# A decoder block with routed experts: f32 router logits by token, four reorderings of dense stages, and seven earlier expert loads

## The chip, the core and the metric

The kernel runs on one core of a Trainium2 chip. The metric is device time in microseconds, from the start of the program to its end. The core has five engines, each with its own instruction stream: TensorE (PE, with its weight loads as PEld), VectorE (DVE), ScalarE (ACT), GpSimd (POOL) and SyncE (SP), which here only issues DMAs. They meet through semaphores. 16 DMA engines move the data.

## What is computed

Two blocks in sequence on 256 tokens of width 1024, in f32. The second one ends in cross attention to a memory and a mixture of experts:

```python
h = h + memory_cross_attention(rms_norm_2(h, norm_xattn[i]), rms_norm_2(mem, norm_mem[i]), w_xq[i], w_xkv[i], w_xo[i])
h = h + hierarchical_moe(rms_norm_2(h, norm_moe[i]), ...)
```

The first block has sparse attention (compressed, selected and windowed keys) and retention with rotated queries and keys; their outputs go through `w_nsa_o` and `w_ret_o` and are merged. The second has a state-space branch (SSD), latent attention, cross attention with four heads, and the router: four group logits pick one of four groups, 8 expert logits of that group give the two best experts, and each token is the weighted sum of two of 32 experts (1024 to 256 to 1024).

## The kernel before, in words

**Dense stages.** Each weight matrix is cut into units of at most 128 x 2048 elements (4 slices of 128 rows by 512 columns); `unit_plan` lists the 112 units in the order in which all engines take them. SP loads unit n into one of three buffers `raw` (L511 to L519), ScalarE rounds it to `whi` (L584, `hi_upto`), POOL makes the rest `wlo = raw - whi` (L562; for the first 21 units VectorE does half), and TensorE does three fp32r matmuls per slice: hi times hi, hi times lo, lo times hi. `whi` and `wlo` have three buffers too: the whi of unit n waits until unit n - 3 is used up on TensorE (semaphore `weights_used`), and SP loads raw n when the wlo of unit n - 3 is made (`lo_ready`). In `tm` units (L2000 to L2002) the activations are stationary and 512 weight columns move; in `fm` units (L2053 to L2055) the weights are stationary and 256 tokens move. Activations come as `xhi` and `xlo`: transposed on TensorE, copied by ScalarE (`hi_parts`, L597), subtracted by VectorE (`lo_parts`, L1065 and L1067).

**Order.** Every engine's program is written out by hand, so TensorE's order and ScalarE's order of `hi_upto` calls between other work are both fixed. `bank_plan` deals the eight PSUM banks to jobs in three pools: G (banks 0 to 3, dense results), W (4 to 6, attention) and O (bank 7, attention outputs).

**Places that the change touches.** In the sparse-attention loop (16 steps u) VectorE scales weights and copies transposed ones (`pTn`, L1073); at u = 1, 4, 8 and 12 it also rotates a quarter of the retention queries and keys (`rotate`, L1077 to L1083). After retention TensorE does `ya0`, waits for the gated output (`xn`, L1367), transposes it (L2103), then `ya1`, `yb0`; ScalarE makes the xhi of that output, two squares of the memory, and then the whi of `yb0` part 1. At the end of SSD TensorE does `ys0` parts 0 and 1, the transposes of the last group (`y_transposed(3)`, L2433), then `ys0` parts 2, 3 and `ys1`. Then `wp0`, `wp1`; `xk1`, `xv0` (keys and values of the memory), transposes of h (L2092), `xv1`, `xq0`; then four cross-attention heads (scores L2502, transposes L2510, outputs L2521) with the two parts of `xq1` and the first parts of `xo0`, `xo1` among them; `pair_ends` does the last halves of `xo0`, `xo1`, tile by tile.

**Router and experts.** x is transposed (L2552), split into xhi and xlo with the gain, multiplied with the router's 36 columns (L2561 to L2563), copied (`lgt`), transposed back (L2570) and scaled by the row's root and biased (L1759). `first_of` (L1765 to L1776) finds the largest of a row and its first place, with a wait after each operation; it is called for the group and the two experts. Meanwhile TensorE splits xn into three bf16 parts (`rest`, L2583 and L2584), with extra matmuls (`keep_clock`, L2576) between. The mask `msum` (L1795) leads over counts (L2614) to `pick`, and `gather` (L2608) builds the rows of a pair of experts. Then 24 pairs follow: 16 with the experts' weights, 8 for overflow, whose loads move data only where an expert has too many tokens. Each pair uses six ring loads (gate, up and down for two experts). The ring has 18 places of 8 KB per partition; SP issues load n (L536, L544) when its place is free: five places lie apart, the others in what the dense stages held.

```python
if 5 <= n < 8:
    sp.wait_ge(lo_ready, NU - 7 + n)
if n == 8:
    sp.wait_ge(weights_used, NU - 1)
if n == 14:
    sp.wait_ge(weights_used, NU)
if n >= NRING:
    held, which_part, _ = RING[n - NRING]
    sp.wait_ge(sem(("first_used", "gu_full", "y_full")[which_part]), held + 1)
```

Of the kernel before, what the change touches and what calls it, by code (L numbers as in the profile page):

```python
# [21 lines left out]
P, TT, S, DM = 128, 2, 256, 1024  # L22
UW = 2048
NRAW, NSPL = 3, 3
# [29 lines left out]
def unit_plan():  # L54
# [59 lines left out]
    for i in range(2):  # L114
        add(f"xv{i}", "w_xkv_2", 1024, r(1024 + 512 * i, 1536 + 512 * i))
    for i in range(2):
        add(f"xq{i}", "w_xq_2", 1024, r(512 * i, 512 * i + 512))
# [23 lines left out]
def bank_plan(units):  # L141
# [45 lines left out]
    for n in ("wp0", "wp1", "xk1", "xv0"):  # L187
        gemm(n)
    G += [("h", j) for j in range(4)]
    for n in ("xv1", "xq0", "xq1", "xo0", "xo1"):  # L190
        gemm(n)
    G += [("m", j) for j in range(4)]
    gemm("rt", [("rt", 0)])
# [30 lines left out]
    O += [("xO", h) for h in range(4)]  # L224
    W += [("rtt", 0), ("ds", 0), ("cn", 0), ("od", 0), ("pT", 0), ("ws", 0)]
# [17 lines left out]
def program(nc, x_d, mem_d, pos_d, cst_d, sml_d, dec_d, npost_d, nfin_d, w_d, ew_d, out_d):  # L243
# [15 lines left out]
    with ctx:  # L259
# [142 lines left out]

        rtl = small("rtl", [P, 8, TT * 36])
        lgt = at("lgt", a[0], [36, S])
# [9 lines left out]
        mval = at("mval", a[0] + 2 * KB, [P, NOVER, NEXP])  # L414
        nfin = small("nfin", [P, DM])
# [23 lines left out]
        slots = [early + 8 * KB * i for i in range(5)]  # L439
        slots += [base + 8 * KB * i for i in (1, 2, 0)]  # L440
        slots += [base + 8 * KB * i for i in (4, 7, 5, 8)] + [base + 80 * KB, base + 96 * KB]
# [56 lines left out]
        def _(sp):  # L498
# [14 lines left out]
            with sp.Fori(NSHARE // NRAW + 1, NU // NRAW) as i:  # L513
# [3 lines left out]
            for n in range(NU // NRAW * NRAW, NU):  # L517
                sp.wait_ge(lo_ready, n + 1 - NRAW)
                sp.dma_start(raw[:, n % NRAW, :], w_d[n]).then_inc(raw_loaded[n % NRAW], 16)  # L519

            sp.wait_ge(weights_used, UNIT["wp1"][-1] + 1)
            for n, (j, part, u) in enumerate(RING):
                kind, k = PAIRS[j]
                k = 2 * k + u
                if 5 <= n < 8:
                    sp.wait_ge(lo_ready, NU - 7 + n)
                if n == 8:
# [7 lines left out]
                if kind == "e":  # L535
                    sp.dma_start(dst, ew_d[3 * k + part]).then_inc(ring_loaded[n % NRING], 16)  # L536
                    continue
# [6 lines left out]
                sp.dma_start(dst, ew_d[bass.ds(which * 3 + part, 1), :, :].rearrange("u p n -> (u p) n"), cond=more > 0).then_inc(ring_loaded[n % NRING], 16)  # L544

# [9 lines left out]
        def _(pool):  # L555
# [9 lines left out]
            for n in range(NU):  # L565
                lo(n, WIDTH[n] // 2 if n < NSHARE else WIDTH[n])

# [5 lines left out]
        def _(act):  # L573
# [312 lines left out]
            hi_upto(UNIT["ys0"][1] + 2)  # L886
# [11 lines left out]
            hi_upto(UNIT["xk1"][1] + 2)  # L898
            for j in range(2):
                copy(("xk1", j), kx[:, 4 + 2 * j:6 + 2 * j, :].rearrange("p c s -> p (c s)"))  # L900
            hi_upto(UNIT["xv0"][1] + 2)
            hi_parts("h", 8, 0, D("g_xa"))
            hi_upto(UNIT["xv1"][1] + 2)
# [10 lines left out]
            def cross_hi(h):  # L914
                wait_full(act, ("xO", h))
                act.activation(xhi[:, 8 + 2 * h:10 + 2 * h, :], pj(("xO", h))[:, :].rearrange("p (c s) -> p c s", s=S), ACT.Copy).then_inc(sem("xhi_ready"), 1)

            query_copies(0)
            cross_exps(0)
            hi_upto(UNIT["xq1"][0] + 2)  # L920
            copy(("xT", 0), pxT[:, 0, :])
            cross_exps(1)
            query_copies(1)
            cross_hi(0)
            copy(("xT", 1), pxT[:, 1, :])
            cross_exps(2)
            cross_hi(1)
# [17 lines left out]

            act.activation(negid[:, :], ident, ACT.Copy, scale=-1.0)
# [59 lines left out]
        def _(dve):  # L1006
# [300 lines left out]
            for u in range(16):  # L1307
# [9 lines left out]
                if u in (1, 4, 8, 12):  # L1317
                    n = (1, 4, 8, 12).index(u)
# [390 lines left out]
            for t in range(TT):  # L1709
                copy(("xv1", t), vx[:, t, 512:1024])  # L1710
# [12 lines left out]
            def cross_lo(h):  # L1723
                hi_seen[0] += 1
                dve.wait_ge(sem("xhi_ready"), hi_seen[0])
                release(v.tensor_tensor(xlo[:, 8 + 2 * h:10 + 2 * h, :], pj(("xO", h))[:, :].rearrange("p (c s) -> p c s", s=S),
                                        xhi[:, 8 + 2 * h:10 + 2 * h, :].bitcast(f32), ALU.subtract), ("xO", h))
# [3 lines left out]
            cross_lo(0)  # L1731
            cross_weights(2)
            cross_lo(1)
            cross_weights(3)
            cross_lo(2)
# [13 lines left out]
            lo_parts("m", 8, 0, D("g_moe"))  # L1749
# [5 lines left out]
            copy(("rt", 0), lgt[:, :], rows=slice(0, 36), cols=slice(0, S))  # L1755
# [7 lines left out]
            def first_of(src, w, mx, out):  # L1763
# [5 lines left out]
                do(v.tensor_scalar(out, out, -1000.0, 1000.0, ALU.mult, ALU.add))  # L1769
                sync()  # L1770
# [1048 lines left out]
```

## Time and profile before

| | |
|---|---|
| median of 3 runs | 1019.95 us (1018.63 to 1020.64) |
| profiled execution | 1022.26 us, span 1020.5 us |
| TensorE matmul busy | 969.5 us (95%) |
| VectorE, ScalarE, POOL busy | 575.0, 429.3, 518.2 us |
| DMA | 230.23 MB, mean 226 GB/s |

The span is the part of the profiled execution between its first and last recorded instruction. A matmul's recorded duration contains the filling of the array, so matmuls in sequence overlap, and their pace is read from the distance of their starts or from a count in a stretch. An f32 matmul that isn't a transpose has two records. An idle time is put down to what ended it. The rows that the prediction uses stand below, behind the change.

### The profile page before, as it was taken

What the parts mean: (1) busy time and instruction counts of PE and PEld (TensorE: products, weight loads), DVE (VectorE), ACT (ScalarE), POOL (GpSimd) and SP (SyncE); (2) the same over time, 40 slices, a digit from 0 to 9 for tenths busy, and PEclk for the clock granted to TensorE, in tenths of its full rate; (3) what the DMA queues carried; (4) which work ended last, traced back from release to release, by engine and by line L of the source; (5) the groups of instructions that cost most, each with busy time, mean ns of one, the idle gap of its engine ahead of it and who ended that gap; (6) DMA issues with size and microseconds to landing.
All of it is one profiled execution on the core that took longest, in us unless ns stands there. A gap on an engine that the chain in (4) does not pass through costs nothing.

```text
span 1020.5 us, 19349 instructions
## 1 busy us (share of the span) xinstructions
PE 969.5 (95%) x7741; PEld 798.2 (78%) x7742; DVE 575.0 (56%) x1393; ACT 429.3 (42%) x657; POOL 518.2 (51%) x403
## 2 busy tenths in 40 slices
PE   5999999999999999999999999999998999999985
PEld 4878979989989999999978899887975555555542
DVE  7876578576564746764349983232126654554542
ACT  5464345425454755655445453344433211112212
POOL 4558554466886977667677459888640000000000
PEclk9999999999999999999999999999999999999998
DMA  7656533244565643343343235754478999999993
GB/s 286 224 211 223 171 118 125 104 148 163 198 256 186 222 178 139 127 163 110 139 165 124 83 125 179 271 190 167 163 288 320 406 399 420 419 419 419 421 420 136
DMA packets 33063, 230.23 MB, mean 226 GB/s; under 512 B 3792, under 2 KB 3920, under 8 KB 5840
## 3 DMA queue, kind: packets, MB, share of 16 engines
q1 hardware_dynamic: 31248, 220.88, 57.0%
q10 hardware_dynamic: 1728, 8.13, 2.2%
q8 instruction: 62, 1.02, 0.4%
q14 instruction: 25, 0.20, 0.1%
HBM read 275.66 MB, written 3.67 MB: 274 GB/s over the span
## 4 chain that ended last, share of the span: by engine, by line
PE 68%; DVE 10%; DMA 2%; ACT 2%; POOL 1%; issue 1%; ACTq 0%; DVEq 0%; SPq 0%
PE ps L2053 9%; PE ps L2055 8%; PE ps L2054 8%; PE ps L2668 8%; PE ps L2000 5%; PE ps L2002 4%; PE ps L2001 4%; PE ps L2680 4%; PE ps L2608 3%; DMA ring<-in_experts 2%; PE ps L2696 2%; POOL wlo L562 1%; PE ps L2133 1%; PE ps L2118 1%; PE ps L2123 1%
## 5 line engine op out<-in xcount | busy, mean ns | idle before, releaser
L562 POOL TENSOR_TENSOR wlo<-raw,whi 128x512 fp32r<-128x512 f32 (+1 forms) x398 | 517.8, 1335 | 248.7 <-ACT whi L584 248.6
L584 ACT ACTIVATE whi<-raw 128x2048 fp32r<-128x2048 f32 (+4 forms) x112 | 207.8, 1857 | 134.8 <-PE ps L2002 71.5
L2053 PE MATMUL ps<-xhi,whi 128*128 128x256 f32 x896 | 260.5, 291 | 0.6 <-POOL wlo L562 0.5
L2055 PE MATMUL ps<-xlo,whi 128*128 128x256 f32 x896 | 254.0, 284 | 0.0
L2054 PE MATMUL ps<-xhi,wlo 128*128 128x256 f32 x896 | 254.0, 283 | 0.0
L2053 PEld LDWEIGHTS ps<-xhi,whi 128*128 128x128 f32 x896 | 172.3, 192 | 3.2 <-issue 1.6
L2054 PEld LDWEIGHTS ps<-xhi,wlo 128*128 128x128 f32 x896 | 172.3, 192 | 1.4 <-issue 1.0
L2055 PEld LDWEIGHTS ps<-xlo,whi 128*128 128x128 f32 x896 | 172.2, 192 | 0.0
L2000 PE MATMUL ps<-whi,xhi 128*128 128x512 f32 (+3 forms) x330 | 129.1, 391 | 3.4 <-POOL wlo L562 1.4
L2002 PE MATMUL ps<-whi,xlo 128*128 128x512 f32 (+3 forms) x330 | 125.5, 380 | 0.0
L2001 PE MATMUL ps<-wlo,xhi 128*128 128x512 f32 (+3 forms) x330 | 125.2, 380 | 0.0
L2668 PE MATMUL ps<-ring,xw 128*32 128x256 f32 x1536 | 89.1, 384 | 2.4 <-DMA ring<-in_experts 2.4
L2668 PEld LDWEIGHTS ps<-ring,xw 128*32 128x32 f32 x1536 | 50.1, 111 | 46.1 <-issue 17.8
L2000 PEld LDWEIGHTS ps<-whi,xhi 128*128 128x128 f32 x330 | 62.4, 189 | 16.6 <-issue 3.6
L2001 PEld LDWEIGHTS ps<-wlo,xhi 128*128 128x128 f32 x330 | 62.4, 189 | 11.6 <-issue 1.0
L2002 PEld LDWEIGHTS ps<-whi,xlo 128*128 128x128 f32 x330 | 62.2, 189 | 11.5
L1889 DVE SCALAR_TENSOR_TENSOR yhl<-ps,wslot,yhl 64x512 fp32r<-64x512 f32 x48 | 36.0, 750 | 56.4 <-ACT yhl L973 56.1
L972 ACT ACTIVATE yhl<-ps,wslot 128x512 fp32r<-128x512 f32 x24 | 16.5, 687 | 106.0 <-PE ps L2680 100.4
L1096 DVE TENSOR_TENSOR wlo<-raw,whi 128x512 fp32r<-128x512 f32 (+1 forms) x42 | 46.8, 1159 | 6.7 <-ACT whi L584 6.5
L2680 PE MATMUL ps<-ring,aT 128*32 128x512 f32 x384 | 46.2, 598 | 0.8 <-DVE aT L1877 0.8
L1261 DVE TENSOR_REDUCE stat<-ps 128x1 f32<-128x128 f32 (+1 forms) x36 | 10.9, 302 | 58.4 <-PE ps L2118 38.3
L2608 PEld LDWEIGHTS ps<-pick,xb 128*128 128x128 bf16 x576 | 32.3, 98 | 10.3 <-issue 8.6
(481 smaller groups left out, 1369.0 us busy)
## 6 DMA issues: line engine op xcount, KB each, us to landing
ring<-in_experts SPq DMA_DIRECT2D x144, 1024.0 KB
raw<-in_weights SPq DMA_DIRECT2D x112, 1024.0 KB, 4.8
x<-in_x SPq DMA_DIRECT2D x2, 512.0 KB, 4.5
mem<-in_mem ACTq DMA_DIRECT2D x2, 512.0 KB, 8.0
mem_parts<-xhi ACTq DMA_DIRECT2D x1, 1024.0 KB, 4.1
mem_parts<-xlo ACTq DMA_DIRECT2D x1, 1024.0 KB, 9.1
xhi<-mem_parts ACTq DMA_DIRECT2D x1, 1024.0 KB, 6.6
xlo<-mem_parts ACTq DMA_DIRECT2D x1, 1024.0 KB, 11.2
```

The lines of the kernel that those rows point to most:

```text
L562: ins = pool.tensor_tensor(wlo[:, j, c], raw[:, j, c], whi[:, j, c].bitcast(f32), ALU.subtract)
L584: act.activation(whi[:, n % NSPL, 0:w], raw[:, n % NRAW, 0:w], ACT.Copy).then_inc(hi_ready, 1)
L1096: ins = v.tensor_tensor(wlo[:, n % NSPL, c], raw[:, n % NRAW, c], whi[:, n % NSPL, c].bitcast(f32), ALU.subtract)
L2000: mm(out, lh, rh, start=first, stop=False, skip_group_check=skip)
L2001: mm(out, lh, rl, start=False, stop=False, skip_group_check=skip)
L2002: return mm(out, ll, rh, start=False, stop=last, skip_group_check=skip)
L2053: mm(o_, wh[:, k, cc], hi[:, k0 + r0 + k, :], start=first, stop=False, skip_group_check=True)
L2054: mm(o_, wl[:, k, cc], hi[:, k0 + r0 + k, :], start=False, stop=False, skip_group_check=True)
L2055: ins = mm(o_, wh[:, k, cc], lo[:, k0 + r0 + k, :], start=False, stop=last, skip_group_check=True)
L2608: ins = mm(out[:, 4 * TS * (k % 4):4 * TS * (k % 4) + 4 * TS], xb[:, part, t, k * P:k * P + P], pick[:, g % 2, t, :], start=t == part == 0 ...
L2668: ins = mm(ps[0][q:q + TS, 0:256], xw[:, j // 2 % 2, 4 * part + k, s:s + TS], wt[u][:, k, 256 * h:256 * h + 256], start=first, stop=last)
L2680: ins = mm(ps[3][q:q + TS, :], aT[:, 2 * TS * k + TS * u:2 * TS * k + TS * u + TS], wt[u][:, k, 512 * h:512 * h + 512], start=k == 0, stop ...
```

## The change

Units: the fourth unit of `ys0` and the first of `ys1` change places, and the units of xk1, xv and xq are reordered (xv0, xk1 part 0, xq0, xk1 part 1, xq1, xv1). TensorE's order follows; xv1 and the halves of xk1 and xq1 are spread among the cross-attention steps. The cross outputs go to the first half of xhi and xlo, so the second half is free when xv1 is used up and becomes ring places 5 and 6.

Router: tile 0 of x is transposed between the last dense units, tile 1 after them; ScalarE and VectorE copy the transposes as they are (`xT`). POOL multiplies the router's weights with the gain (`wr`) in place of a wlo. 16 f32 matmuls with 128 tokens stationary and 36 columns moving give the logits by token. `first_of` leaves out one operation, and `-1e30` is applied in the operation that masks the groups.

Expert loads: numbers 0 to 4 are issued after the raw loads of five units from the fifth after `wp1` on, 5 and 6 after the raw loads of xo1 part 0 and xo0 part 1; 5 first waits until xv1 is used up. 7 to 9 wait for the last wlos, 10 to 13 for the last dense unit, 14 to 17 for the logits.

```diff
+    last = plan[-8:]
+    del plan[-8:]
+    plan += last[:3] + [last[4], last[3]] + last[5:]
     add_pair("wp", "w_o_2")
+    add("xv0", "w_xkv_2", 1024, r(1024, 1536))
     add("xk1", "w_xkv_2", 1024, r(512, 1024))
...
+    late = plan.pop()
+    add("xq0", "w_xq_2", 1024, r(0, 512))
+    plan.append(late)
+    add("xq1", "w_xq_2", 1024, r(512, 1024))
+    add("xv1", "w_xkv_2", 1024, r(1536, 2048))
...
+            early_unit = UNIT["wp1"][-1] + 5
+            turns = early_unit // NRAW
...
+                if n == 5:
+                    sp.wait_ge(weights_used, UNIT["xv1"][-1] + 1)
+                if 7 <= n < 10:
+                    sp.wait_ge(lo_ready, NU - 9 + n)
+                if n == 10:
                     sp.wait_ge(weights_used, NU - 1)
                 if n == 14:
-                    sp.wait_ge(weights_used, NU)
+                    wait_full(sp, ("rtt", 0))
...
+            early_loads = dict(zip((0, 1, 2, 3, 4, 7, 8), range(7)))
+            for n in range(turns * NRAW, NU):
+                sp.wait_ge(lo_ready, n + 1 - NRAW)
+                sp.dma_start(raw[:, n % NRAW, :], w_d[n]).then_inc(raw_loaded[n % NRAW], 16)
+                if n - early_unit in early_loads:
+                    expert_load(early_loads[n - early_unit])
+            for n in range(7, len(RING)):
+                expert_load(n)
...
             y_square(7)
-            hi_upto(UNIT["ys0"][1] + 2)
+            hi_upto(UNIT["ys0"][2] + 2)
             y_hi(3)
...
+            cross_exps(3)
+            hi_upto(UNIT["xv1"][1] + 2)
+            for h in (2, 3):
+                copy(("xT", h), pxT[:, h % 2, :])
             hi_upto(UNIT["xo0"][0] + 2)
             for h in (2, 3):
-                copy(("xT", h), pxT[:, h % 2, :])
                 cross_hi(h)
             hi_upto(UNIT["xo1"][1] + 1)
...
                 if t == 0:
+                    tokens_copied(0)
+                    tokens_copied(1)
                     first_part(0)
-            hi_upto(UNIT["xo1"][1] + 2)
-            hi_parts("m", 8, 0, D("g_moe"))
+            tokens_copied(3)
             first_part(1)
...
-                if u in (1, 4, 8, 12):
-                    n = (1, 4, 8, 12).index(u)
+                if u in (4, 8, 12, 13):
+                    n = (4, 8, 12, 13).index(u)
...
-            lo_parts("m", 8, 0, D("g_moe"))
+            wait_full(dve, ("m", 2))
+            release(v.tensor_copy(xT[:, 0:4, P:S], pj(("m", 2))[:, :].rearrange("p (c s) -> p c s", s=P)), ("m", 2))
             norm_tile("m", x, xn, "mn_ready", 1)
...
-                do(v.tensor_scalar(out, out, -1000.0, 1000.0, ALU.mult, ALU.add))
-                sync()
                 it = C("iota")[:, 0:w].unsqueeze(1).to_broadcast([P, TT, w])
-                do(v.tensor_tensor(out, out, it, ALU.add))
+                do(v.scalar_tensor_tensor(out, out, -1000.0, it, ALU.mult, ALU.add))
...
             gemm("ya0", fm, xhi, xlo, 8, 4)
+            fm("ya1", 0, xhi, xlo, 8, 4, cols=(0, 1))
             pe.wait_ge(sem("or_gated"), 8)
             transposes("or", 8, tiles(xn))
-            gemm("ya1", fm, xhi, xlo, 8, 4)
+            fm("ya1", 0, xhi, xlo, 8, 4, cols=(2, 3))
...
             ssd_out(0, 1)
+            ssd_out(0, 2)
             y_transposed(3)
-            for i, g in ((0, 2), (0, 3), (1, 0), (1, 1), (1, 2), (1, 3)):
+            for i, g in ((1, 0), (0, 3), (1, 1), (1, 2), (1, 3)):
...
+            cross_output(1)
+            tm("xv1", 0, xhi, xlo, 8, toks=(0,))
             cross_scores(2)
-            cross_output(1)
+            tm("xv1", 0, xhi, xlo, 8, toks=(1,))
             cross_scores(3)
+            tm("xv1", 1, xhi, xlo, 8, toks=(0,))
+            cross_transposed(2)
+            tm("xv1", 1, xhi, xlo, 8, toks=(1,))
+            cross_transposed(3)
             wait_done(pe, ("xO", 1))
-            tm("xo0", 0, xhi, xlo, 8)
-            cross_transposed(2)
+            tm("xo0", 0, xhi, xlo)
             cross_output(2)
-            cross_transposed(3)
             cross_output(3)
-            tm("xo1", 0, xhi, xlo, 8)
+            tm("xo1", 0, xhi, xlo)
...
+            def logits(t, cs):
+                for k in cs:
+                    if k % 4 == 0:
+                        wait_done(pe, ("m", 2 * t + k // 4))
+                    ins = mm(pj(("rtt", 0))[:, 64 * t:64 * t + 36], xT[:, k, t * P:t * P + P], wr[:, k, :], start=k == 0, stop=k == 7, skip_group_check=True)
+                return ins
...
+            pair_ends("xo0", "xo1", xhi, xlo, between=lambda: tokens_transposed(0))
             begin(("rtt", 0))
+            pe.wait_ge(lo_ready, NU)
+            logits(0, range(0, 4))
+            tokens_transposed(1)
+            logits(0, range(4, 8))
+            end(logits(1, range(8)), ("rtt", 0))
...
             keep_clock(1)
-            rest(2, 1)
...
             end(ins, ("cn", 0))
+            rest(2, 1)
             keep_clock(1)
             gather(0, 0)
```

## Rows read from the trace of the kernel before

**Rows 1.** Stretches of 5 us: busy us (instructions) per engine, clock, DMA share, GB/s.

```profile
775.00:780.00 5.00, 3.30 (x27) 2.59 (x26) 2.96 (x8) 4.61 (x11) 0.00 (x0) 1.00 0.73 275
...
800.00:805.00 5.00, 5.00 (x82) 3.68 (x70) 2.97 (x12) 0.97 (x2) 0.00 (x0) 1.00 0.96 349
...
835.00:840.00 5.00, 5.00 (x71) 2.40 (x73) 3.01 (x7) 1.26 (x2) 0.00 (x0) 1.00 0.98 354
```

**Rows 2.** Timeline of SP: start us, us, line, operation, count.

```profile
775.02 3.18 SPq L536 DMA_DIRECT2D ring<-in_experts  x6
...
781.96 1.76 SPq L536 DMA_DIRECT2D ring<-in_experts  x4
```

**Rows 3.** TensorE's waits, whole span: us in total, times, longest us.

```profile
PE ps L2668 <- DMA ring<-in_experts: 2.4, 1, 2.4
...
PE ps L2123 <- DVE pTn L1073: 2.1, 2, 1.6
...
PE ps L2103 <- DVE xn L1367: 1.9, 1, 1.9
...
PE ps L2433 <- DVE zt L1631: 1.5, 1, 1.5
...
PE ps L2521 <- DVE xlo L1726: 1.1, 1, 1.1
...
PE ps L2502 <- issue: 0.8, 1, 0.8
...
PE ps L2521 <- ACT pxT L602: 0.7, 1, 0.7
```

**Rows 4.** Timeline of TensorE: transposes behind the last dense matmul, and the first gather.

```profile
774.83 2.26 PE L2552 MATMUL ps<-cst,x 128*128 128x128 f32 x16
...
795.41 2.85 PE L2608 MATMUL ps<-pick,xb 128*128 128x128 bf16 x48 [0.83 <-DVE pick L1810]
```

**Rows 5.** Timeline of VectorE: one line of the rotation, at u = 1 and at u = 8.

```profile
139.41 1.52 DVE L1079 TENSOR_TENSOR ropetmp<-qk,cst 128x256 f32<-128x256 f32 x1
...
165.94 0.42 DVE L1079 TENSOR_TENSOR ropetmp<-qk,cst 128x256 f32<-128x256 f32 x1
```

**Rows 6.** Stretches of ys1 (fm) and xo (tm): TensorE's busy us (records), clock, DMA share, GB/s.

```profile
625.00:645.00 20.00, 20.00 (x169) 1.00 0.59 211
758.40:768.40 10.00, 10.00 (x46) 1.00 0.38 133
```

**Rows 7.** Timeline of POOL: the wlos from yb0 part 1 on.

```profile
244.32 18.84 POOL L562 TENSOR_TENSOR wlo<-raw,whi 128x512 fp32r<-128x512 f32 x15 [7.57 <-ACT whi L584]
```

**Rows 8.** Timelines of POOL and TensorE: the wlos from ys0 part 2 on; the last group's transposes.

```profile
609.79 30.44 POOL L562 TENSOR_TENSOR wlo<-raw,whi 128x512 fp32r<-128x512 f32 x24 [3.97 <-ACT whi L584]
...
614.08 1.09 PE L2433 MATMUL ps<-cst,zt 128*128 128x128 f32 x8 [1.50 <-DVE zt L1631]
```

**Rows 9.** DMA issues of the page: count, KB each, median us from issue to landing.

```profile
raw<-in_weights SPq DMA_DIRECT2D x112, 1024.0 KB, 4.8
```

**Rows 10.** Timelines of VectorE and TensorE between the logits and the counts.

```profile
784.68 0.42 DVE L1759 SCALAR_TENSOR_TENSOR rtl<-ps,stat,sml 128x36 f32<-128x36 f32 x2 [0.47 <-PE ps L2570]
...
785.52 0.17 DVE L1769 TENSOR_SCALAR rtl<-rtl 128x8 f32<-128x8 f32 x1
...
790.31 0.22 DVE L1795 TENSOR_TENSOR msum<-oh 128x64 f32<-128x64 f32 x1
...
791.10 1.02 PE L2576 MATMUL ps<-cst 128*128 128x512 f32 x2
792.01 0.60 PE L2584 MATMUL ps<-xb,negb 128*128 128x512 bf16 x2
792.45 0.33 PE L2614 MATMUL ps<-msum,cst 128*128 128x64 f32 x2
```

**Rows 11.** Group of TensorE's instructions with 24 columns: busy us, mean ns, idle before.

```profile
L2641 PE MATMUL ps<-which_pair,which_slot 128*128 128x24 f32 x8 | 1.1, 272 | 0.5 <-DVE which_pair L1916 0.5
```

**Rows 12.** Stretch of 1 us in the router: TensorE's busy us (records), clock, DMA share, GB/s.

```profile
786.00:787.00 1.00, 1.00 (x2) 0.50 0.99 418
```

More of the change, by code:

```diff
@@ L186, in bank_plan @@
     G += [("y", 6), ("y", 7)]
-    for n in ("wp0", "wp1", "xk1", "xv0"):
+    for n in ("wp0", "wp1", "xv0"):
         gemm(n)
     G += [("h", j) for j in range(4)]
-    for n in ("xv1", "xq0", "xq1", "xo0", "xo1"):
+    for n in ("xk1", "xq0", "xq1", "xv1", "xo0", "xo1"):
         gemm(n)
-    G += [("m", j) for j in range(4)]
-    gemm("rt", [("rt", 0)])
     W += [("kT", 0), ("hs", 0), ("Sc", 0), ("Tc", 0)]
@@ L516, in _, with expert_load @@
                     sp.dma_start(raw[:, j, :], w_d[bass.ds(i * NRAW + j, 1), :, :].rearrange("u p n -> (u p) n")).then_inc(raw_loaded[j], 16)
[L517 to L522, printed above, removed]
+            def expert_load(n):
+                j, part, u = RING[n]
                 kind, k = PAIRS[j]
                 k = 2 * k + u
[L525 to L527 removed]
+                if n == 0:
+                    sp.wait_ge(weights_used, UNIT["wp1"][-1] + 1)
+                if n == 5:
[3 more added lines that the diff above has]
+                if n == 10:
                     sp.wait_ge(weights_used, NU - 1)
                 if n == 14:
[L530 removed]
+                    wait_full(sp, ("rtt", 0))
                 if n >= NRING:
@@ L563, in lo @@
                 ins.then_inc(lo_ready, 1)
-            for n in range(NU):
+            for n in range(NU - 1):
                 lo(n, WIDTH[n] // 2 if n < NSHARE else WIDTH[n])
+            pool.wait_ge(sem("sml_loaded"), 16)
+            pool.wait_ge(hi_ready, NU)
+            pool.tensor_tensor(wr[:, :, :],
+                               raw[:, (NU - 1) % NRAW, 0:288].rearrange("p (k e) -> p k e", e=36),
+                               D("g_moe").unsqueeze(2).to_broadcast([P, 8, 36]), ALU.mult).then_inc(lo_ready, 1)
             pool.wait_ge(sem("mn_ready"), 2)
@@ L915, in cross_hi @@
                 wait_full(act, ("xO", h))
-                act.activation(xhi[:, 8 + 2 * h:10 + 2 * h, :], pj(("xO", h))[:, :].rearrange("p (c s) -> p c s", s=S), ACT.Copy).then_inc(sem("xhi_ready"), 1)
+                act.activation(xhi[:, 2 * h:2 * h + 2, :], pj(("xO", h))[:, :].rearrange("p (c s) -> p c s", s=S), ACT.Copy).then_inc(sem("xhi_ready"), 1)
             query_copies(0)
+            hi_upto(UNIT["xk1"][1] + 2)
             cross_exps(0)
+            for j in range(2):
+                copy(("xk1", j), kx[:, 4 + 2 * j:6 + 2 * j, :].rearrange("p c s -> p (c s)"))
             hi_upto(UNIT["xq1"][0] + 2)
@@ L1725, in cross_lo @@
                 dve.wait_ge(sem("xhi_ready"), hi_seen[0])
-                release(v.tensor_tensor(xlo[:, 8 + 2 * h:10 + 2 * h, :], pj(("xO", h))[:, :].rearrange("p (c s) -> p c s", s=S),
-                                        xhi[:, 8 + 2 * h:10 + 2 * h, :].bitcast(f32), ALU.subtract), ("xO", h))
+                release(v.tensor_tensor(xlo[:, 2 * h:2 * h + 2, :], pj(("xO", h))[:, :].rearrange("p (c s) -> p c s", s=S),
+                                        xhi[:, 2 * h:2 * h + 2, :].bitcast(f32), ALU.subtract), ("xO", h))
             cross_weights(0)
@@ L1731, in _ @@
             cross_lo(0)
+            cross_lo(1)
             cross_weights(2)
-            cross_lo(1)
             cross_weights(3)
+            for t in range(TT):
+                copy(("xv1", t), vx[:, t, 512:1024])
             cross_lo(2)
@@ L1775, in first_of @@
                 sync()
-                do(v.tensor_tensor(out, it, col(mx + 2, 2).unsqueeze(2).to_broadcast([P, TT, w]), ALU.is_equal))
+                do(v.scalar_tensor_tensor(out, it, -1000.0, col(mx + 2, 2).unsqueeze(2).to_broadcast([P, TT, w]), ALU.add, found))
                 sync()
@@ L2080, in pair_ends @@
                             ins.then_inc(weights_used, 1)
+                            if between and name == a:
+                                between()
             def transposes(name, nct, src, ready=None, count=0):
@@ L2485, in _ @@
             pe.wait_ge(sem("mem_back"), 32)
-            gemm("xk1", fm, xhi, xlo, 8)
             gemm("xv0", tm, xhi, xlo, 8)
             transposes("h", 8, tiles(xn), "hn_ready", 2)
-            gemm("xv1", tm, xhi, xlo, 8)
+            fm("xk1", 0, xhi, xlo, 8)
             gemm("xq0", fm, xhi, xlo, after="h")
```

80 lines of the change are left out of this document (34 added, 46 removed).

## The prediction

> **What bounds the kernel now.** I read the page first, then the trace stretch by stretch from the end backwards. TensorE is busy nearly all through, but that mixes two stages with different limits. In the expert stage the DMA engines are full: 420 GB/s from 776 us on, with dips at 800 us and between 830 and 840 us [rows 1]. An expert load of 1024 KB (1.049 MB) takes 2.5 us there. Of the 96 loads that move data, 8 have landed before 775 us; six are issued when the last dense unit is used, four when the logits are done [rows 2], and the others as ring places come free, from 801 us. 88 loads x 2.5 from 776 us end at 996 us, and with the dips at about 1000 us. TensorE's list of waits has 2.4 us for an expert load [rows 3], in the last two pairs. So the end is set by the expert stream, with TensorE's chain of 24 pairs 2.4 us inside it: a gain has to move both, the start of the stream (the dense end, 774.8 us) and the start of the pairs (first gather, 795.4 us) [rows 4]. Ahead of 774.8 us TensorE works nearly without a gap; what it waits for is short, and listed [rows 3].
>
> All times are on the clock of this execution. It took 1022.3 us, the span of 1020.5 and 1.8 around it; the median of the runs, 1019.95 us, is 2.3 less. A shift worked out here is taken off both.
>
> **The change part by part.** *Retention rotations in the sparse-attention loop, from u = 1, 4, 8, 12 to 4, 8, 12, 13.* The rotation at u = 1 has two-input VectorE operations of 1.52 us while POOL works; the same line takes 0.42 us later [rows 5]. The copy pTn behind it is late: TensorE waits for it twice, 2.1 us together [rows 3]. Without it these waits go, and some 0.2 us for refilling the array: -2.3 us. The rotation now at u = 13 takes about 2.2 us (six operations of 0.42, overlapping); VectorE waits for ScalarE in each of the last steps, which covers it: 0. Bounds 0 and +2.6, the latter if it is as slow as the old one (5.3 us) with 0.5 us of slack behind it. The GPSIMD Engine Reference of the Trainium skill (1. Specifications) says that POOL's SBUF interfaces are shared with VectorE, which collides in operations with two SBUF inputs. The 1.52 against 0.42 us agrees with it; by that rule the moved rotation is slow again if POOL happens to work beside it.
>
> *Half of ya1 ahead of the transposes of the retention output.* It fills the wait of 1.9 us for xn [rows 3] with 24 matmuls of 0.12 us (169 records in 20 us [rows 6]), 2.9 us. But yb0 part 1 hangs on another chain: these transposes, eight xhi copies, two squares of the memory, then on ScalarE its whi and on POOL its wlo, the first 4 of 15 pieces of 1.26 us from 244.3 us [rows 7], ready at 249.4 us. TensorE reaches it today at 250.4 us (transposes to 238.8, 96 matmuls). With the transposes 0.8 us later the wlo is ready at 250.2 us; TensorE, 2.1 us early, waits there. What is late next takes the gain: 0. Bounds 0 and -2.1 us.
>
> *ys0 part 2 ahead of the transposes of the last SSD group.* They wait 1.5 us for zt and start at 614.1 us [rows 8]. The unit put in front has its whi made only after the last square, by ScalarE's order; its wlo, the first 4 of 24 pieces from 609.8 us, is ready at 614.9 us [rows 8]. TensorE, free at 612.4 us, waits 2.6 us for that in place of 1.7, and the 1.1 us of transposes that lay in the shadow come behind: +0.9 us. Bounds +1.1 and -1.7 us.
>
> *The cross-attention stage.* xk1 and xv1 now fill the places behind scores, transposes and outputs; the work stays. The waits for the first scores (0.8, named "issue") and for pxT before the third output (0.7) go; the fourth output waits today 1.1 us for xlo with a transpose beside it [rows 3]. In the new order it follows the third directly, and ScalarE has, in front of the xhi copy that helps to release their one bank, the whi of xo0 part 1. That whi needs a raw load which SP now issues only after a wait: expert load 5 waits until xv1 is used up, and the raw loads of xo0 part 1, xo1 part 1 and the router stand behind it. A raw load takes 4.8 us to land [rows 9]; behind one expert load 4.8 + 2.5 and an issue of 0.4 us: 7.7 us after xv1's end. TensorE ends the third output 7.6 us after xv1's end (a transpose 0.4, xo0 part 0 24 x 0.227 = 5.5 [rows 6], output 1.7), and then waits for whi 1.9, xhi 0.6, xlo 0.7 and handovers of 0.3: about 3.4 us, where today it is 1.2. xo1 part 1, two loads behind, comes just in time. The transposes of token tile 0, half of the 16 that take 2.26 us [rows 4], move ahead of the dense end: +1.0. Together -0.8 - 0.7 - 1.1 - 0.5 (refills) + 3.4 + 1.0 = +1.3 us. With the raw load in time it is -0.4; if it lands only with all five transfers (15.6 us after xv1's end), +9. I take +1.3: rows 9 is a queue without backlog, and this one has but one load in front.
>
> Sum for the dense end: -2.3 + 0 + 0.9 + 1.3 = **-0.1 us**, so 774.7 us.
>
> *The router.* Today L1759, the first router operation on VectorE, runs at 784.7 us [rows 10], 9.9 us after the dense end: transposes, eight xhi and xlo, 24 matmuls, norm, a copy, transposes back. New, for tile 1: add 0.9, transposes and handover 1.2; then VectorE copies a bank (0.7) and makes root and norm behind ScalarE's square (2.9 more), while TensorE does 16 f32 logit matmuls, two records each, 0.134 us a record by the nearest row (eight of 24 columns in 1.1 us [rows 11]), 4.3 us, half of them under the copies. Both ends meet 5.5 us after the dense end: -4.4. For the record 0.22 us, as for one of 512 bf16 columns [rows 10], is the upper bound, +1.4 us; half of 0.134 the lower, no gain, as VectorE is then last. The search loses four operations of about 0.21 us with their waits (L1769, in three calls, and L1783) [rows 10]: -0.85. Its mask is done today at 790.5 us, but TensorE takes it only at 792.45 us [rows 10]: it ran its residual matmuls at half clock from 786 to 789 us [rows 12], after 5 us nearly without work. In the new order logits and transposes keep it at work until the residuals. These take 4 x 0.91 + 4 x 0.22 = 4.5 us [rows 10], and the last of them goes behind the counts: TensorE is ready 11 us after the dense end, the mask 10.5. The first gather comes 3.0 us later, as today [rows 10, 4]: 13.9 us after the dense end, not 20.6: **-6.7 us**.
>
> *Seven expert loads among the dense ones.* Loads 0 to 4 go out from about 680 us beside raw loads that land 5 us or more ahead of their use, at a DMA share of 0.59 [rows 6]; with that lead they cost nothing, without it up to 2.5 us each. Ten loads and not eight are down at the dense end: 2 x 2.5 = -5.0 us. The ring is full at 18. Eight loads are left to bridge the time until its first place comes free, 20 us in 19 us (13.9, gather 2.9, 0.5, first weights 1.8); today it is ten in 26. So the dip at 800 us (1 - 349/420 of 5 us = 0.85) goes, and those of 830 to 840, where SP waits for pairs (the larger 0.8 us [rows 1]), shrink by some 1 us. Stream: -0.1 - 5.0 - 0.85 - 1 = **-7.0 us**.
>
> **Sum.** Pairs 6.8 us earlier, stream 7.0 us earlier, TensorE's wait for it at the end about as it is: -7 us. 1022.3 - 7 = 1015.3 us for the profiled execution, 1019.95 - 7 = **1013.0 us** for the median.
>
> **Rivals.** *All reorderings pay.* Waits of 2.3, 2.1, 1.7 and 3.1 us go without successors, with the tile's transposes -8.2 for the dense end and -15 for stream and pairs: 1005 us. For it: every filler is longer than its wait. Against: rows 7 and 8.
> *The clock falls again.* If short logits don't hold it, the residuals lose 1.7 us; the pairs gain 5, and ring places hold the stream to that: 1015 us. For it: it fell in this place [rows 12]. Against: no idle stretch of TensorE over about 1 us is left there.
> *POOL beside the rotation at u = 13.* Dense end +2.6 us: 1015.6 us. Against: POOL has idle stretches of 6 us around there.
> *Slower: SP's wait in front of the last raw loads.* Each microsecond that the raw load of xo0 part 1 lands later than 7.7 us after xv1's end goes into the dense end and so into both chains; 7 us more eat the whole gain. With all five transfers landing together it is 7.9 us, and TensorE's idle stretch of 11 us would drop its clock too, 1.7 us: 1022.6 us. For it: three raw loads behind a wait for TensorE are new. Against: it needs loads of one queue that share the engines instead of following each other.
> *No effect.* If the stream's 96 loads had a fixed start, the router's gain would become a longer wait in the last pairs: 1019 us. Against: ten loads down, not eight.
>
> **Chances.** Forecast 0.55, all pay 0.12, clock 0.13, POOL 0.06, SP's wait 0.07, no effect 0.07. A difference of 0.2%, 2 us, is about what a measurement of this kernel tells from none. Faster: 0.55 + 0.12 + 0.13 + 0.06 = 0.86; same 0.07; slower 0.07. The range for 8 in 10 reaches from 1007 us (three quarters of the first rival's extra) to 1017 us (clock and POOL together, or 4 us more of late raw load).
>
> **What would show it.** Right: no wait for pTn near 144 us; a wait of some 2 us for wlo before yb0 part 1 and of 2.6 us before ys0 part 2; the whi of xo0 part 1 right behind its raw load, and 3 to 4 us without matmuls before the last cross output; L1759's successor 5 to 6 us after the dense end, full clock there, first gather near 789 us; the stream full from 776 to 993 us; a wait for a load in the last two pairs. Wrong: a dense end later than 778 us, half clock in the residuals, or a stream with gaps.

## The result and the profile after

The changed kernel takes 1016.7 us (median of 20 runs, 1013.7 to 1019.5); the kernel before takes 1019.1 us beside it (20 runs, 1015.5 to 1024.4). The ratio is 0.9973, with a 95% interval of 0.9961 to 0.9984: 2.8 us faster, where 7 were forecast. The profiled execution took 1017.2 us. Its span is 6.8 us shorter than that of the profiled execution before. So the forecast holds for this pair of executions, and for the median it does not. The question is where some 4 us went.

The page of the changed kernel, span and busy time:

```profile
span 1013.7 us, 19307 instructions
...
PE 968.4 (96%) x7747; PEld 800.9 (79%) x7748; DVE 569.0 (56%) x1381; ACT 427.8 (42%) x652; POOL 516.9 (51%) x403
```

TensorE's waits in the changed kernel, as in [rows 3] (us in total, times, longest):

```profile
PE ps L2084 <- POOL wlo L582: 4.9, 3, 2.7
PE ps L2555 <- DVE xlo L1759: 2.9, 1, 2.9
...
PE ps L2707 <- DMA ring<-in_experts: 2.1, 1, 2.1
```

The waits for pTn, xn and zt of [rows 3] are gone. In their place stand waits for wlo and a longer one before a cross output. The timeline of TensorE shows where (start, duration; the bracket is the idle time ahead and what ended it):

```profile
248.95 0.39 PE L2084 MATMUL ps<-xhi,whi 128*128 128x256 f32 x1 [1.72 <-POOL wlo L582]
...
613.92 0.39 PE L2084 MATMUL ps<-xhi,whi 128*128 128x256 f32 x1 [2.66 <-POOL wlo L582]
...
755.11 1.10 PE L2555 MATMUL ps<-pxT,vx 128*128 128x256 f32 x4 [2.93 <-DVE xlo L1759]
...
789.14 2.85 PE L2646 MATMUL ps<-pick,xb 128*128 128x128 bf16 x48 [0.48 <-DVE pick L1841]
```

These are yb0 part 1, ys0 part 2, the last cross output and the first gather, which was at 795.4 us [rows 4]. How the third came about stands in the timelines of SP and ScalarE:

```profile
744.57 0.33 SPq L547 DMA_DIRECT2D ring<-in_experts  x1
744.94 0.43 SPq L560 DMA_DIRECT2D raw<-in_weights  x1
...
751.85 1.91 ACT L609 ACTIVATE whi<-raw 128x2048 fp32r<-128x2048 f32 x1 [6.23 <-DMA raw<-in_weights]
```

Expert load 5 goes out when xv1 is used up, the raw load of xo0 part 1 behind it, and ScalarE gets it 7.3 us after xv1 (forecast 7.7, where the median of all raw loads is 4.8 [rows 9]). Stretches of the changed kernel, as in [rows 1] and [rows 12]: TensorE's clock is the third number from the end, then DMA share and GB/s.

```profile
758.00:759.00 1.00, 1.00 (x4) 0.81 (x3) 0.69 (x1) 1.00 (x2) 0.79 (x1) 0.50 0.56 229
```

```profile
785.00:790.00 5.00, 4.52 (x32) 2.50 (x31) 3.99 (x18) 4.08 (x8) 0.00 (x0) 1.00 1.01 423
...
800.00:805.00 5.00, 4.48 (x60) 2.48 (x56) 3.21 (x14) 1.26 (x2) 0.00 (x0) 1.00 1.02 419
...
835.00:840.00 5.00, 5.00 (x58) 2.83 (x59) 2.13 (x5) 0.67 (x3) 0.00 (x0) 1.00 1.01 418
```

In the router TensorE has its full clock (1.00, where [rows 12] have 0.50), and the dips of the stream at 800 and 835 us [rows 1] are filled. But at 758 us, right behind the new wait of 2.93 us, stands a half-clock stretch (1.2 GHz in place of 2.4) that the kernel before doesn't have there.

### The profile page after: what moved, and what is told of

Same layout as the page of the kernel before. It is cut to its first block, busy times and chain, and to the rows that moved or that the text cites. A ratio compares the mean times of both kernels' runs of the same rounds, so it can differ in the third digit from the quotient of the medians.

```text
span 1013.7 us, 19307 instructions
## 1 busy us (share of the span) xinstructions
PE 968.4 (96%) x7747; PEld 800.9 (79%) x7748; DVE 569.0 (56%) x1381; ACT 427.8 (42%) x652; POOL 516.9 (51%) x403
## 4 chain that ended last, share of the span: by engine, by line
PE 79%; DVE 9%; DMA 3%; ACT 3%; POOL 3%; issue 2%; ACTq 0%; DVEq 0%; SPq 0%
PE ps L2084 9%; PE ps L2085 9%; PE ps L2086 9%; PE ps L2031 8%; PE ps L2033 8%; PE ps L2032 8%; PE ps L2707 8%; PE ps L2719 4%; PE ps L2646 3%; POOL wlo L582 3%; DMA ring<-in_experts 2%; PE ps L2735 2%; PE ps L2151 1%; ACT whi L609 1%; PE ps L2166 1%
## 5 line engine op out<-in xcount | busy, mean ns | idle before, releaser
L2033 PE MATMUL ps<-whi,xlo 128*128 128x512 f32 (+3 forms) x330 | 125.9, 382 | 0.0
L2032 PE MATMUL ps<-wlo,xhi 128*128 128x512 f32 (+3 forms) x330 | 125.7, 381 | 0.0
L1131 DVE TENSOR_TENSOR wlo<-raw,whi 128x512 fp32r<-128x512 f32 (+1 forms) x42 | 49.8, 1230 | 6.8 <-ACT whi L609 6.6
## 6 DMA issues: line engine op xcount, KB each, us to landing
ring<-in_experts SPq DMA_DIRECT2D x144, 1024.0 KB
raw<-in_weights SPq DMA_DIRECT2D x112, 1024.0 KB, 4.8
mem_parts<-xhi ACTq DMA_DIRECT2D x1, 1024.0 KB, 4.5
mem_parts<-xlo ACTq DMA_DIRECT2D x1, 1024.0 KB, 8.0
xhi<-mem_parts ACTq DMA_DIRECT2D x1, 1024.0 KB, 4.9
xlo<-mem_parts ACTq DMA_DIRECT2D x1, 1024.0 KB, 11.4
```

The costliest lines, as they stand in the source:

```text
L1131: ins = v.tensor_tensor(wlo[:, n % NSPL, c], raw[:, n % NRAW, c], whi[:, n % NSPL, c].bitcast(f32), ALU.subtract)
L2032: mm(out, lh, rl, start=False, stop=False, skip_group_check=skip)
L2033: return mm(out, ll, rh, start=False, stop=last, skip_group_check=skip)
```

## The experiments

Each kernel is compared with the kernel before on the same chip. The differences in us are the ratio times that kernel's median. "The changed kernel" without a number is -2.8 us (-4.1 in its second comparison, below).

**The kernel before again.** No edit.

> The kernel before, unchanged, to see how its executions differ among themselves. The shift of -7 us was worked out on one profiled execution of 1022.3 us; the comparison of many gave -2.8 us. Theory 1 (an untypical base): that execution had more half-clock stretches of TensorE than most (three in its page, at 304, 785 and 994 us), so typical spans lie near 1016 to 1018 us, not at 1020.5, with a mean granted clock above 0.988, and time falls as the clock rises, by about 1 us for each 0.001 or less. Theory 2 (the base is typical, and the change loses elsewhere): spans scatter around 1020 us and don't go with the clock. Time against the kernel before: 0 in both.

Measured: ratio 1.0005 (0.9986 to 1.0023). The spans of 75 executions of this kernel (all comparisons together) reach from 1013.7 to 1024.0 us, with a median of 1017.8. They go with the mean granted clock: 1015.2 us in the median at 0.997, 1016.9 at 0.995, 1021.1 at 0.992. The execution that the forecast used had 1020.5 us. Its extra isn't all clock: the last gating of the retention output is slow in it. VectorE's timeline, first of the kernel before as predicted on, then of its second profile:

```profile
234.82 2.21 DVE L1367 SCALAR_TENSOR_TENSOR xn<-xn,zr 128x256 f32<-128x256 f32 x2
```

```profile
236.97 0.84 DVE L1367 SCALAR_TENSOR_TENSOR xn<-xn,zr 128x256 f32<-128x256 f32 x2
```

Each row holds two operations. TensorE waits 1.9 us for the first pair [rows 3] and 0.52 us for the second, and 0.53 or 0.54 us in four more profiles with this order. In the first, POOL worked on a wlo until 236.75 us, through nearly all of both operations; in the second only through their first 0.24 us. This agrees with the sharing that the Trainium skill (GPSIMD Engine Reference, 1. Specifications) gives for VectorE operations with two SBUF inputs. So theory 1 holds, with a part of its own: the wait of 1.9 us that the split of ya1 was to fill stands in one of six profiles; the other five have 0.5 us. Why POOL was late in that one was not followed.

**SP's wait moved.**

```diff
-early_loads = dict(zip((0, 1, 2, 3, 4, 7, 8), range(7)))
+early_loads = dict(zip((0, 1, 2, 3, 4), range(5)))
...
-for n in range(7, len(RING)):
+for n in range(5, len(RING)):
```

> The changed kernel, with expert loads 5 and 6 issued after the last raw load and not among them, so SP's wait for xv1 stands in front of no raw load. Theory 1 (the new waits before units cost time, with a half-clock stretch of their own behind them): the wait of 2.9 us before the last cross output and the half clock at 756 to 760 us go, the dense end comes 2.9 + 1.7 = 4.6 us earlier, and with it the stream and the pairs: about -7.4 us against the kernel before. Theory 2 (the end is held by something with a fixed start): the dense end moves, the time stays at -2.8 us, and the wait for an expert load in the last pairs grows by what the dense end gained. Between them, if the half clock appears somewhere else instead: -5.7 us.

Measured: 0.9940 (0.9919 to 0.9961), -6.1 us. TensorE's timeline and two stretches of it:

```profile
757.48 1.97 PE L2555 MATMUL ps<-pxT,vx 128*128 128x256 f32 x8 [1.50 <-DVE xlo L1759]
```

```profile
250.00:251.00 1.00, 0.82 (x5) 0.82 (x6) 0.00 (x0) 1.00 (x1) 1.00 (x2) 0.78 0.00 0
251.00:252.00 1.00, 1.00 (x7) 1.00 (x7) 0.00 (x0) 0.70 (x1) 1.00 (x2) 0.50 0.74 131
...
758.00:759.00 1.00, 1.00 (x6) 0.90 (x5) 0.00 (x0) 0.00 (x0) 0.00 (x0) 1.00 0.99 418
```

The wait shrinks to 1.5 us, not to nothing (the xlo takes its time), and the half clock at 758 us goes. A half-clock stretch stands at 250 us instead, behind the wait before yb0 part 1, which the changed kernel's first profile lacks. The time lies between the -7.4 of theory 1 and the -5.7 for half clock elsewhere, and its interval (-8.3 to -4.0) holds both. Theory 2, an end with a fixed start, falls: the wait for an expert load stays at 2.1 us.

**The whi of ys0 part 2 earlier.**

```diff
+hi_upto(UNIT["ys0"][2])
 y_square(7)
 hi_upto(UNIT["ys0"][2] + 2)
```

> The changed kernel, with the whi of ys0 part 2 made on ScalarE before the last square of the SSD output instead of behind it. ScalarE waits 4.5 us in front of that square, so this costs nothing there. The wait of 2.65 us for the wlo before ys0 part 2 goes, and its 24 matmul triples then lie over the wait for the last group's transposes, as the reordering has it. Theory 1: the wait goes without a successor, -2.65 us against the changed kernel, -5.4 us against the kernel before. Theory 2 (another late operation takes its place, as it did in the changed kernel): the next unit or wp0 waits instead, and the time stays at -2.8 us.

Measured: 0.9931 (0.9907 to 0.9954), -7.0 us. The wait of 2.66 us has no successor: theory 1. The gain is 1.6 us more than expected, but the interval (-9.5 to -4.7) holds the expected -5.4; half clock that goes in some executions (below) would be part of the difference.

**Three waits mended.** Both edits, and the whi of yb0 part 1 earlier:

```diff
-hi_upto(UNIT["ya0"][0] + 2)
+hi_upto(UNIT["ya0"][0] + 3)
 hi_parts("or", 8, 0)
```

> The changed kernel with both of these and, third, the whi of yb0 part 1 made on ScalarE before the copies of the transposed retention output (it waits 8.6 us there). The waits of 1.73, 2.65 and 2.93 us go. Theory 1: -7.3 us and the half-clock stretch of 1.7 us, so -9 us against the changed kernel, -11.8 us against the kernel before, and less scatter between executions. Theory 2: the stream holds the end, and the waits for expert loads in the pairs take up more than half of it: -5 us or less against the kernel before.

Measured: 0.9882 (0.9859 to 0.9905), -12.0 us, as theory 1 has it: the best kernel here, at 1008.5 us. Its timeline of TensorE, at the last cross output and the wait for an expert load:

```profile
748.65 1.53 PE L2556 MATMUL ps<-pxT,vx 128*128 128x256 f32 x6 [1.50 <-DVE xlo L1760]
...
979.94 1.29 PE L2708 MATMUL ps<-ring,xw 128*32 128x256 f32 x20 [2.10 <-DMA ring<-in_experts]
```

The dense end is 8 us earlier than in the changed kernel, and so is the landing of the last awaited load, 988.1 there. The stream follows the dense end.

**The rotations alone.** The steps (4, 8, 12, 13) in the kernel before.

> The kernel before with one part of the change alone: the retention rotations at steps 4, 8, 12 and 13. Theory 1 (a wait of TensorE that goes shows in the time one for one, half-clock stretches aside): the two waits for pTn go, 2.1 us, and -2.1 to -2.3 us against the kernel before. Theory 2 (the moved rotation at step 13 is slow there too, or its neighbours wait): 0.

Measured: 0.9975 (0.9960 to 0.9991), -2.5 us. Theory 1.

**The clock held in the router of the kernel before.**

```diff
+pe.wait_ge(bank_done[7], TOTAL[7])
+keep_clock(1)
 begin(("rt", 0))
...
 ins.then_inc(weights_used, 1)
+keep_clock(2)
 begin(("rtt", 0))
```

> The kernel before with three extra f32 matmuls of 512 columns (1.0 us each at full clock) in TensorE's idle stretches of the router, one behind the transposes of x (idle 1.7 us), two behind the logits (idle 2.4 us). Nothing waits for them. Theory 1 (the half-clock stretch at 786 us belongs to every execution, and the pairs hold the end): the residual matmuls run at full clock, the first gather comes 1.7 us earlier, and the time is 1.7 us less. Theory 1a (the stretch is there in some executions only): between 0 and -1.7 us, with less scatter. Theory 2 (the stream of expert loads holds the end, the pairs don't): first gather 1.7 us earlier in the profile, 0 in the time, and the wait for a load in the last pairs 1.7 us longer.

Measured: 0.9992 (0.9975 to 1.0010). A stretch and the wait for an expert load:

```profile
786.00:787.00 1.00, 1.00 (x4) 0.37 (x3) 0.87 (x5) 0.19 (x1) 0.00 (x0) 1.00 1.03 434
```

```profile
990.06 1.29 PE L2670 MATMUL ps<-ring,xw 128*32 128x256 f32 x20 [1.78 <-DMA ring<-in_experts]
```

The half clock is gone, the first gather comes 1.7 us earlier after the dense end (18.9 for 20.6 us), and the awaited load 2.1 us earlier (217.2 us after the dense end for 219.1 to 219.5). The wait for it did not grow, so theory 2 falls by this profile. The time shows it only as -0.8 us, with an interval from -2.6 to +1.0, which does not tell -1.7 from 0.

**No expert load among the raw loads.** `early_loads` empty, all expert loads behind the loop.

> The changed kernel with all expert loads behind the last raw load, none among the raw loads. The seven ring places stay. Theory 1 (the prediction's: what counts is how many loads are down at the dense end): SP's wait for xv1 stands in front of no raw load, as in the run with that wait moved, so the dense end gains as there (-3.3 us against the changed kernel). The loads start when the router's raw load is issued, near 748 us, and ten of 2.5 us need until 773 us, so ten are down at the dense end as well: -6 us against the kernel before. Theory 2 (the early issue itself pays): five loads that were down by 710 us are now five loads of 2.5 us later, and the stream and the end come up to 12 us later: slower than the kernel before by 6 us.

Measured: 0.9942 (0.9920 to 0.9964), -5.9 us: theory 1. SP's timeline, and stretches up to the dense end at 774.3 us:

```profile
749.28 46.20 SPq L547 DMA_DIRECT2D ring<-in_experts  x22
```

```profile
750.00:755.00 5.00, 3.68 (x17) 2.81 (x15) 0.65 (x1) 0.60 (x1) 3.99 (x4) 1.00 0.88 369
755.00:760.00 5.00, 4.82 (x22) 4.09 (x23) 0.73 (x2) 2.41 (x2) 0.33 (x1) 1.00 1.00 424
...
770.00:775.00 5.00, 5.00 (x32) 4.34 (x30) 3.72 (x12) 2.14 (x3) 0.00 (x0) 1.00 1.01 423
```

The stream is full 20 us ahead of the dense end, and at 755 to 760 us TensorE has its full clock.

The last awaited load comes 214.0 us after the dense end, instead of 212.0 in the run with five early loads and 212.3 in the changed kernel. Theory 1 got the time, but its ten loads were not all down at the dense end: the packets that had landed by then are 136.0 MB before, 138.1 MB in the changed kernel (two loads of 1.05 MB more, as forecast) and 136.5 MB here. So the early issue of five loads is worth some 2 us there, and the wait that comes with the two others costs more.

**ya1 and ys0 back in the old order.**

```diff
-fm("ya1", 0, xhi, xlo, 8, 4, cols=(0, 1))
...
-fm("ya1", 0, xhi, xlo, 8, 4, cols=(2, 3))
+gemm("ya1", fm, xhi, xlo, 8, 4)
...
-ssd_out(0, 2)
 y_transposed(3)
-for i, g in ((1, 0), (0, 3), (1, 1), (1, 2), (1, 3)):
+for i, g in ((0, 2), (0, 3), (1, 0), (1, 1), (1, 2), (1, 3)):
```

with the units and ScalarE's order to match.

> The changed kernel with two of its four reorderings undone: ya1 whole behind the transposes of the retention output, and ys0 part 2 behind those of the last SSD group. Theory 1 (both reorderings only exchange one wait for another, as the prediction has it): ya1 0, ys0 -0.9 us, so -0.9 us against the changed kernel, and up to 1.5 us more because the half clock at 250 to 253 us, which two of three executions show behind the new wait for yb0 part 1, goes with it: -3.7 to -5.2 us against the kernel before. Theory 2 (the reorderings pay): slower than the changed kernel by 2 to 4 us, so 0 against the kernel before.

Measured: 0.9916 (0.9892 to 0.9940), -8.6 us. Undoing two of the four reorderings makes the kernel faster than the change, and by more than theory 1 expected: -5.2 lies outside the interval (-11.0 to -6.1). Theory 2 falls.

**The changed kernel again.** No edit.

> The changed kernel, unchanged, for a second profile and more executions. Theory 1: the three new waits have half-clock stretches behind them in many executions; three of four kernels with the new wait before yb0 part 1 show one at 250 to 253 us, which the first profile of the changed kernel happens to lack. Expected: about -2.8 us against the kernel before, a mean clock of 0.989 to 0.994, and a profile with half clock behind at least one of the waits at 249, 614 and 755 us. Theory 2 (the granted clock falls at random places): half clock elsewhere, and not behind these waits.

Measured: 0.9960 (0.9942 to 0.9979), -4.1 us. Its profile has half clock behind the waits at 614 and 757 us, and none behind that at 249 us, as theory 1 allows.

**The waits bridged**, in the same comparison:

```diff
+def bridge(bank, n):
+    for _ in range(n):
+        mm(bank[:, 0:256], ident, cst[:, 0:256], start=True, stop=True)
...
-gemm("yb0", fm, xhi, xlo, after="or")
+fm("yb0", 0, xhi, xlo, after="or")
+bridge(ps[7], 3)
+fm("yb0", 1, xhi, xlo, after="or")
...
+bridge(pj(("seg", 15)), 5)
 ssd_out(0, 2)
...
 cross_output(2)
+bridge(pj(("xS", 3)), 5)
 cross_output(3)
```

> The changed kernel with extra f32 matmuls of 256 columns (0.5 us each) on an unused bank, in front of the three new waits: three before yb0 part 1 (wait 1.73 us), five before ys0 part 2 (2.65 us), five before the last cross output (2.93 us). What TensorE waits for comes when it did, so the waits as such stay; only TensorE no longer stands still. Theory 1 (half-clock stretches behind these waits cost time of their own, 1.3 to 1.7 us each where they come): no half clock at 250, 615 and 756 us, less scatter, and 2 to 3.5 us less than the changed kernel: -5 to -6 us against the kernel before. Theory 2 (only the length of the waits costs): as the changed kernel, -2.8 us.

Measured: 0.9942 (0.9924 to 0.9960), -5.9 us. Stretches of 6 us behind the three waits, first in the changed kernel's second profile, then bridged:

```profile
248.00:254.00 6.00, 5.31 (x44) 5.32 (x45) 0.69 (x1) 2.22 (x2) 6.00 (x6) 1.00 0.51 176
612.00:618.00 6.00, 4.41 (x24) 4.41 (x25) 0.42 (x1) 0.96 (x1) 6.00 (x6) 0.72 0.48 175
754.00:760.00 6.00, 3.29 (x9) 2.70 (x10) 0.69 (x1) 1.84 (x2) 4.57 (x4) 0.76 1.00 423
```

```profile
248.00:254.00 6.00, 5.57 (x43) 5.09 (x42) 0.69 (x1) 3.04 (x3) 6.00 (x6) 1.00 0.50 175
612.00:618.00 6.00, 5.51 (x39) 4.92 (x38) 1.27 (x1) 1.81 (x1) 6.00 (x5) 1.00 0.38 126
754.00:760.00 6.00, 5.05 (x23) 3.97 (x23) 1.38 (x2) 3.11 (x4) 4.99 (x4) 1.00 0.82 345
```

In the first stretch neither has half clock; in the two others it goes. What TensorE waits for comes no earlier, and yet the time is what theory 1 expected: eleven of the twelve executions of the changed kernel take longer than the slowest of the six bridged ones (1014.45 us). The six spans lie within 1.3 us (1011.0 to 1012.3), those of the changed kernel within 6.2 (1009.7 to 1015.9). So half clock behind the waits costs time of its own.

**ya1 alone back in the old order.** The ya1 part of the edit that put ya1 and ys0 back.

> The changed kernel with ya1 whole behind the transposes of the retention output again, the rest as changed. Three of four profiles of the kernel before's order show a wait of 0.5 us for xn there and not the 1.9 us of the profile on which the forecast rests. Theory 1: so the split exchanges 0.5 us for 1.73 us and brings a half-clock stretch of 1.4 us in three executions of four: -1.3 - 1.0 = -2.3 us against the changed kernel, -5 us against the kernel before. Theory 2 (the forecast's term, nothing gained and nothing lost): as the changed kernel, -2.8 us.

Measured: 0.9958 (0.9944 to 0.9971), -4.3 us, and so 0.2 us less than the changed kernel beside it, with some 2 us of uncertainty. Theory 1's -2.3 lies at the edge. Its profile has neither the wait before yb0 part 1 nor half clock behind it, but half clock at 612 and 756 us. How the gain of the two old orders divides between them is not settled by these times.

## Why the forecast missed the size

The profiles cut the dense stage into stretches that each hold one step of the change. The marks are starts in TensorE's timeline: first dense matmul (A), first retention output matmul (B), first transpose of the merged stream, L2092 (C), first matmul of wp0 (D), dense end (E), the matmul behind the wait for an expert load in the last pairs (F). In us:

| stretch, step | before: as predicted on; others | changed: first profile; others with this step | forecast | typical |
|---|---|---|---|---|
| A to B, rotations | 186.1; 186.4, 187.3 | 183.8; nine, 184.1 to 185.2 | -2.3 | -1.9 |
| B to C, ya1 | 99.3; 98.0 three times | 99.3; 99.2, 100.7 three times | 0 | +1.2 and +0.9 |
| C to D, ys0 | 349.3; 349.4, 349.3, 347.9 | 350.3; 350.2, 350.2, 350.3, 351.7 | +0.9 | +0.9 and +0.9 |
| D to E, cross attention | 125.0; 123.9 to 125.1 | 126.3; 126.4, 126.8, 126.9, 127.3 | +1.3 | +2.2 |
| E to F, router and stream | 219.5; 219.1, 219.2 | 212.3; seven, 212.0 to 212.3 | -6.9 | -7.0 |

Two rows need a word. Where B to C is 100.7, half clock stands at 250 us (three of five profiles with this wait): 1.5 us. C to D holds 1.5 us of half clock at about 304 us in many profiles of either kernel, which the change doesn't touch; taken off, it is 347.9 us before and 348.8 in the new order, with 1.5 us more in the three of five profiles that have half clock behind the wait for ys0 part 2. The typical column takes 3/5 of 1.5, 0.9 us, for each. Its sum is -2.8 us; the forecast's is -7.0.

It is chance that -2.8 us is also the time of the first comparison, as the table leaves out both ends of the span. Ahead of A stand 15.1 to 16.1 us before and 15.1 to 16.2 after, +0.3 in the mean. Behind F stand 25.5 to 27.1 us in the four profiles before and 24.9 to 26.5 in nine after, -1.1 in the mean; half clock stands there in three of the four and in four of the nine. The forecast had no term for either. With them the sum is -3.6 us, between the measured -2.8 and -4.1.

**Held.** *Rotations*: no wait for pTn, -1.9 for -2.3, and -2.5 alone. *The new waits as such*: 1.72 us before yb0 part 1 (forecast some 2), 2.66 before ys0 part 2 (forecast 2.6), 2.93 before the last cross output (3.4), each from the cause given: an earlier place in TensorE's order, and ScalarE's order or SP's wait as before. *Dense end*: 775.8 us for 774.7, its first matmul 1.0 us later than before. *Router*: L1759's successor (L1794) at 781.05 us, 5.3 us after the dense end (forecast 5.5 us, though its four terms 0.9, 1.2, 0.7 and 2.9 add up to 5.7), first gather 13.3 us after it (13.9). *Stream*: full from 780 us (forecast 776), with the two more loads down, and about -7.0 in every profile with the changed router and early loads; without early loads it is -5.2. Pairs and stream move together.

**Failed: the term "What is late next takes the gain: 0" of ya1.** It set the new wait against a wait of 1.9 us that five other profiles of this order show as 0.5 us. Against 0.5 the split costs 1.2 us, by the stretches; the time of the run with ya1 alone undone, 0.2 us less than the changed kernel, is too uncertain to show it. In the profiled pair the term comes out as forecast, 99.3 us in both, which is luck and no evidence for it.

**Failed: the price of a new wait was its length.** That half clock follows a wait entered the forecast only in the router, as a gain, and in two rivals. Behind the new wait before the last cross output it stands in all five profiles with a wait of 2.8 us or more, and in none of the eight with 1.5 us or less. Behind the two others it stands in three of five, and at each of these two places in none of the eight profiles without the wait. The terms of ya1 and ys0 lack 0.9 us each by this.

In D to E another wait hides the size: some 15 us behind D, TensorE waits for a wlo, 0.3 to 1.6 us in profiles of either kernel. Here are the changed kernel's second profile and the bridged one:

```profile
665.85 0.50 PE L2031 MATMUL ps<-whi,m2hi 128*128 128x512 f32 x1 [1.10 <-POOL wlo L582]
```

```profile
664.42 0.49 PE L2031 MATMUL ps<-whi,m2hi 128*128 128x512 f32 x1 [0.29 <-POOL wlo L582]
```

Without it, D to E is 123.5 or 123.6 us in all four profiles of the old order, 125.7 to 125.9 in the five of the new one with half clock, and 124.4 bridged. So half clock costs 1.4 us there, and the new order without it 0.8 us, less than the forecast 1.3, since the wait is 2.9 and not 3.4 us.

Bridging shows that it is the clock: what is waited for comes when it did, C to D is 350.2 us for 351.7 in the second profile, D to E by this count 124.4, and 1.8 us of the changed kernel's time go (-5.9 against -4.1 in the same comparison; each has some 1.8 us of uncertainty, so the size in the time is open, and the stretches carry the argument).

**Failed: the shift of one pair of executions was put on the median.** The profiled execution before had 2.7 us more span than the median of 75, the first changed one as much as the median of 32 (1013.7 us). By medians the span falls by 4.1 us. That the pair shows 6.8 is luck in part: the first has the slow gating of the retention output, and the second no half clock at 249 and 614 us. What lies outside the span is 1.8 us before and 2.1 us after in most executions; why stays open.

Of the rivals, "all reorderings pay" needs the waits to go without successors. They didn't here; with three of ScalarE's and SP's orders mended they do, and -12.0 us of its -15 are there. The clock did not fall in the router. The rotation at u = 13 is not slow beside POOL: it takes 2.2 us in all ten profiles with this step, as forecast. The stream has no fixed start: it moves with the dense end. SP's wait is a cost and no reversal: with 2.9 us and the clock behind it, moving it gains some 2 to 3 us (-6.1 against -2.8 and -4.1).

## What to carry to other kernels

A reordering that fills a wait moves the due time of the next unit: move the preparation of that unit on the other engines, and the load behind it, by the same step, or the wait only changes its name. Before a wait is used as a term, look whether it is in a second execution, and ask what else worked beside the operation that was late. Price a new wait of TensorE at its length and the half clock that may follow it; here, five extra matmuls on an idle bank in front of the wait took the second part away at two places.

## What had not been expected of the hardware

Waits as short as 1.72 us have half clock behind them in some executions and not in others: at 250 us in three profiles of five, of kernels alike up to there, with the same wait to 0.01 us. Of the two profiles of the changed kernel itself one has half clock at 614 us, behind 2.65 us, and one has none, behind 2.66 us. The Trainium skill (TensorE: Matmul & The Clock Gate, Part 1) says of the rise of the clock that the point where it comes varies from run to run; here it is the fall that varies.

Two VectorE operations on two SBUF inputs each that fell beside POOL's subtraction, 2.21 for 0.84 us together, made 1.4 us of the span of one execution, where B to C is 99.3 and not 98.0 us.
